# Gate stage of a decoder step on one core: selection parts regrouped, one-hots carried across blocks, low parts one group later, and the result stored in eight transfers

## The chip, the cores and the metric

The kernel runs on one core of one Trainium2 chip. The metric is device time in microseconds of one execution of the whole program, the median over runs. Times inside the program are counted from the first instruction of one profiled execution.

## The reference, cut to what matters

Two trunk layers of a decoder, for 544 tokens (512 of a prompt, 32 of a sample group) of width 1024. Each layer ends with a product-key retrieval over 128 x 128 experts of one neuron each:

```
q  = (xb @ w_q).reshape(blk, 8, 2, 128)
sc = einsum('nhpd,hpkd->nhpk', q, sub_keys)
sv, si = top_k(sc, 16)
cand = sv[:, :, 0, :, None] + sv[:, :, 1, None, :]
fv, fi = top_k(cand, 16);  eidx = take_along_axis(cidx, fi);  gate = softmax(fv)
act = gelu(einsum('nd,nhed->nhe', xb, u_tab[eidx]))
y   = einsum('nhe,nhed->nd', gate * act, v_tab[eidx])
```

So each token picks 8 x 16 experts with a gate each, and the result is the gated sum of the picked rows of v_tab.

## The kernel before, in words

**Dense tokens and lone tokens.** For the first 384 tokens (three blocks of 128) the kernel does not gather. It computes all 16384 units for them in 128 tiles (`units(e)`, L866: 24 matmuls of 384 columns, each weight in a high and a low part), multiplies the GELU of a tile by a dense gate matrix and multiplies that by the tile of v_tab (`values(e)`, L880). The other 160 tokens gather their rows by indirect DMA.

**The gate stage.** Ahead of the values the kernel must build the gate matrix: for each token a 128 x 128 matrix that holds its 128 gates at (first key, second key). It is a product of two one-hot matrices: `oh2` (VectorE, L1600) and `oh1` (five columns on VectorE, L1605, three on ScalarE, L1084 and L1089, written as an absolute distance and a Relu). TensorE multiplies them for eight tokens at a time, `gate_group(l, g)` (L849): 48 groups a layer, 16 a block. ScalarE evacuates each group into `stage` (`stage_group`, L1147: L1162, and L1156 in two halves for the first of eight groups). After every eight groups SyncE writes `stage` to DRAM in two transfers of 2 MB (`write_gates`, L447), and the first evacuation of the next eight waits for them. I call eight groups that share one filling of `stage` a half.

**What runs between the groups.** `TILES_AFTER` says after which groups one or two of the unit tiles come (after groups 1, 3, 5, 7 of every eight). For each, ScalarE has a step (`tile_step`, L1134): it rounds a later tile to its high part (`hi`, L1035, three tiles ahead) and takes the GELU of the tile before (L1124). VectorE's step makes the low part of the same later tile (`low`, L1614) and waits for ScalarE's high part. SyncE loads the next tile into a buffer when the low part of its earlier tenant is made.

**Selection.** While the groups of block n run, VectorE selects the experts of block n+1 in fifteen parts (`select`, L1504; parts 6 to 14 are comparisons, products and sums over 50 candidates at L1553, L1562, L1569). ScalarE adds the exponentials (`select_exp`, L1109). Then TensorE transposes the three lists (`choice`, L837) and ScalarE copies them to `slT` (L1170, L1173): only then can the one-hots of block n+1 begin (`onehots`, L1075 on ScalarE and L1591 on VectorE). In block 2 VectorE selects for both groups of lone tokens, thirty parts.

**The order on each engine** is written out by hand, and each engine works strictly in that order. VectorE per group q: the one-hots of this group; part q-1 of the selection of the next block; the low parts of the tiles that come after the group before. ScalarE per group: the one-hots of the next group; the evacuation of this group; the steps of the tiles after it. At a block's end ScalarE has no next group to prepare: it evacuates group 15, takes the steps, waits for the lists, copies them, and makes the one-hots of group 0 of the next block. TensorE transposes the lists after group 15 and one unit tile. A group needs both engines' one-hots and the evacuation of the group before the last; VectorE's one-hots need the group before the last multiplied, for their buffer.

**The end.** The last layer's outputs are transposed and added to `xt` by VectorE in nine adds (L1693, L1697). ScalarE waits for all and stores `xt` in one transfer (L1423).

Of the kernel before, what the change touches and what calls it, by code (L numbers as in the profile page):

```python
# [28 lines left out]
P = 128  # L29
D = 1024  # L30
KC = D // P
# [15 lines left out]
ND, NDB = 384, 3  # L47
DENSE, LONE = (0, 1, 2), (4, 3)
# [9 lines left out]
N_EXP = 256  # L58
# [50 lines left out]
TILES_AFTER = [{1: 1, 3: 1, 5: 1, 7: 2}.get(_g % 8, 0) for _g in range(ND // 8)]  # L109
TILES_AFTER[3] = TILES_AFTER[19] = TILES_AFTER[35] = 2  # L110
TILES_AFTER[47] = 0
TILES_BEFORE = [FRONT + sum(TILES_AFTER[:_g]) for _g in range(ND // 8)]
SEL_ORDER = DENSE + LONE
SEL_QUANTA = [(0,), (1, 2), (3, 4, 5), (6, 7), (8,), (9, 10), (11,), (12, 13), (14,)]
EXP_BEFORE = {3: 0}
ACT_OH = 3


ROW_SLOTS = 5
# [84 lines left out]
def build(nc, xT, stream, utab, vtab, params, consts, mconsts, reset, keysT, kcacheT, vcache, kvcache_n, state_h, convT,  # L204
          yT, kwin_p, vwin_p, hs_p, cb_p, kwin_s, vwin_s, hs_s, cb_s):
    ctx = ExitStack()
    with ctx:
# [7 lines left out]
        xt = sb("xt", [P, KC, NT])  # L215
# [186 lines left out]
        s_out = sem("outputs_written")  # L402
# [162 lines left out]
        s_ya = sem("expert_out_added")  # L565
# [42 lines left out]
        def _(pe):  # L608
# [254 lines left out]
            def experts(l):  # L863
# [33 lines left out]
                i = FRONT  # L897
                for g in range(ND // 8):
                    gate_group(l, g)
                    for m in range(TILES_AFTER[g]):  # L900
                        units(i)
                        i += 1
                        if g % 16 == 15 and m == 0:
                            choice(l, g // 16 + 1)
                for i in range(i, AHEAD):
                    units(i)
# [119 lines left out]
        def _(act):  # L1026
# [48 lines left out]
            def onehots(l, n, q):  # L1075

                e = (ND // 8) * l + n * 16 + q
                if n * 16 + q >= 2:
                    act.wait_ge(s_gm, e - 1)
                if e:  # L1080
                    act.wait_ge(s_oha, e)
                for j in range(ACT_OH):
                    c = 8 * q + j
                    ch.done(A.activation(dist[:, j, :], iota, ACT.Abs, scale=-1.0,  # L1084
                                         bias=slT[:, n % 2, 0, c:c + 1]))
                ch.sync()
                for j in range(ACT_OH):
                    c = 8 * q + j
                    m = A.activation(oh1[:, e % 2, j, :], dist[:, j, :], ACT.Relu,  # L1089
                                     scale=slT[:, n % 2, 3, c:c + 1], bias=slT[:, n % 2, 2, c:c + 1])  # L1090
                m.then_inc(s_oha, 1)
# [22 lines left out]
            def experts(l):  # L1114
# [50 lines left out]

                for i in range(FRONT):
                    tile_step(i)
                for n in DENSE:
                    act.wait_ge(s_selT, NDB * l + n + 1)
                    ch.done(A.activation(slT[:, n % 2, 0:3, :], PB[0][:, 0, 0:3 * P].rearrange("p (i r) -> p i r", i=3),  # L1170
                                         ACT.Copy))
                    ch.sync()
                    A.activation(slT[:, n % 2, 3, :], PB[0][:, 0, 2 * P:3 * P], ACT.Copy, scale=-1.0)\  # L1173
                        .then_inc(s_slT, 1)
                    act.wait_ge(s_slT, NDB * l + n + 1)
                    onehots(l, n, 0)
                    for q in range(16):
                        if q + 1 < 16:
                            onehots(l, n, q + 1)
                        stage_group(n, q)  # L1180
                        if q == 6 and n + 1 < NDB:
                            select_exp(l, n + 1)
                        if n + 1 == NDB and q in (4, 11):
                            select_exp(l, NDB + q // 11)
                        for m in range(TILES_AFTER[16 * n + q]):
                            tile_step(TILES_BEFORE[16 * n + q] + m)
# [232 lines left out]
            retrieval(1)  # L1419
            experts(1)  # L1420

            act.wait_ge(s_ya, 2 * (KC + 1))
            act.dma_start(yT.rearrange("(k p) n -> p k n", p=P), xt[:]).then_inc(s_out, 16)  # L1423
            act.wait_ge(s_out, 16 * (2 + 4 + 9 + 1))


        @block.vector
        def _(dve):
# [180 lines left out]
            def experts(l):  # L1609
# [47 lines left out]
                def tile_step(i):  # L1657
                    for j in range(ready_by(i - 1) if i else 3, ready_by(i)):
                        low(t0 + j)
# [7 lines left out]
                for n in DENSE:  # L1667
                    for q in range(16):
                        g = 16 * n + q
                        onehots(l, n, q)  # L1670
                        if n + 1 < NDB and q >= 1:
                            select(l, n + 1, q - 1)
                        if n + 1 == NDB and q >= 1:
                            for part in (2 * q - 2, 2 * q - 1):
                                select(l, NDB + part // NPART, part % NPART)
                        if g:
                            for m in range(TILES_AFTER[g - 1]):
                                tile_step(TILES_BEFORE[g - 1] + m)
                n_row = 0
                for i in range(TILES_BEFORE[-1], N_EXP):  # L1680
                    tile_step(i)
                    if i >= AHEAD - 1 and tile_at(i + 1)[1]:
                        gated_lo(V_SEQ[tile_at(i + 1)[2]])
                    while n_row < rows_by(i):
                        row(n_row)
                        n_row += 1
                    if i >= AHEAD - 3 and tile_at(i + 3)[1]:
                        gate(V_SEQ[tile_at(i + 3)[2]])
# [480 lines left out]
```

## Time and profile before

| what | us |
|---|---|
| median of three runs | 3515.59 |
| lowest and highest of them | 3514.22, 3519.91 |
| the profiled execution, its own time | 3519.11 |
| its span, first to last instruction | 3517.3 |

The profiled execution is 3.5 us above the median, and 1.8 us of it lie around the span. TensorE is busy for 3210.1 us (91%), VectorE for 2725.2 (77%), ScalarE for 1476.8 (42%). These shares are means over very different stages; the gate stages, two of some 300 us, are the part that the change touches, with the last 8 us of the program. In the timeline a row is a start, a duration, an engine, a line and an operation; the bracket at its end tells how long the engine had been idle and who released it.

### The profile page before, as it was taken

What the parts mean: (1) busy time and instruction counts of PE and PEld (TensorE: products, weight loads), DVE (VectorE), ACT (ScalarE), POOL (GpSimd) and SP (SyncE); (2) the same over time, 40 slices, a digit from 0 to 9 for tenths busy, and PEclk for the clock granted to TensorE, in tenths of its full rate; (3) what the DMA queues carried; (4) which work ended last, traced back from release to release, by engine and by line L of the source; (5) the groups of instructions that cost most, each with busy time, mean ns of one, the idle gap of its engine ahead of it and who ended that gap; (6) DMA issues with size and microseconds to landing.
All of it is one profiled execution on the core that took longest, in us unless ns stands there. A gap on an engine that the chain in (4) does not pass through costs nothing.

```text
span 3517.3 us, 48746 instructions
## 1 busy us (share of the span) xinstructions
PE 3210.1 (91%) x18193; PEld 2925.0 (83%) x18193; DVE 2725.2 (77%) x5276; ACT 1476.8 (42%) x2305; POOL 1189.7 (34%) x766
## 2 busy tenths in 40 slices
PE   6898699888899999999968969998879999999998
PEld 6787699888788888888858568988868888888887
DVE  5555268887788888888858855798878888888887
ACT  3653223888533333333323132268864333333332
POOL 2221330000155555555533032100004555555553
PEclk9997899999899999999989979999989999999999
DMA  3111223444699999999942061244449999999997
GB/s 114 54 61 46 78 79 91 148 177 177 228 381 368 369 359 361 368 359 363 367 149 72 1 89 57 70 154 147 178 181 372 378 358 366 366 356 370 361 360 254
DMA packets 424987, 807.81 MB, mean 230 GB/s; under 512 B 233952, under 2 KB 259104, under 8 KB 421280
## 3 DMA queue, kind: packets, MB, share of 16 engines
q1 hardware_dynamic: 318960, 454.23, 38.5%
q0 software_dynamic: 94560, 344.45, 26.3%
q10 hardware_dynamic: 11232, 6.01, 1.3%
q8 instruction: 145, 2.38, 0.3%
q14 instruction: 90, 0.74, 0.1%
HBM read 729.52 MB, written 76.08 MB: 229 GB/s over the span
## 4 chain that ended last, share of the span: by engine, by line
PE 71%; DVE 16%; DMA 5%; ACT 5%; issue 3%; POOL 0%; SPq 0%; DVEq 0%; ACTq 0%; POOLq 0%
PE bank L888 30%; PE bank L876 21%; PE bank L629 14%; DVE cv L1949 3%; DMA gate_matrix<-stage 2%; DVE ring L1614 2%; PE bank L859 2%; DVE oh L1605 1%; DVE oh L1600 1%; DVE pick L1562 1%; PE bank L617 1%; DVE pick L1553 1%; DVE eidx L1569 1%; PE bank L771 1%; ACT oh L1089 1%
## 5 line engine op out<-in xcount | busy, mean ns | idle before, releaser
L876 PE MATMUL bank<-hh,ring 128*128 128x384 f32 x4096 | 1101.8, 342 | 24.1 <-ACT ga L1124 14.9
L1614 DVE TENSOR_TENSOR ring<-raw,ring 128x1024 fp32r<-128x1024 f32 x506 | 616.9, 1221 | 284.4 <-ACT ring L1035 283.5
L2002 POOL DMA_INDIRECT rows<-in_utab,gidx x320 | 451.0, 1409 | 1122.4 <-ACT stage L1162 697.1
L888 PE MATMUL bank<-ring,wh 128*128 128x512 f32 x3072 | 828.3, 391 | 0.9 <-DVE wl L1632 0.9
L876 PEld LDWEIGHTS bank<-hh,ring 128*128 128x128 f32 x4096 | 753.9, 191 | 34.6 <-issue 11.5
L1035 ACT ACTIVATE ring<-raw 128x1024 fp32r<-128x1024 f32 x598 | 622.4, 1053 | 231.5 <-DMA raw<-in_stream 90.3
L876 PE MATMUL bank<-hl,ring 128*128 128x384 f32 x2048 | 692.7, 338 | 0.0
L888 PEld LDWEIGHTS bank<-ring,wh 128*128 128x128 f32 x3072 | 574.3, 188 | 112.4 <-DVE ring L1614 1.2
L2002 POOL DMA_INDIRECT rows<-in_vtab,gidx x320 | 492.5, 1539 | 367.1 <-DVE acc L1654 314.3
L629 PE MATMUL bank<-hh,ring 128*128 128x272 f32 x2752 | 497.1, 300 | 67.4 <-DVE hl L1445 50.6
L1124 ACT ACTIVATE ga<-bank 128x384 f32<-128x384 f32 x256 | 124.6, 487 | 979.0 <-PE bank L876 967.0
L629 PEld LDWEIGHTS bank<-hh,ring 128*128 128x128 f32 x2752 | 412.2, 197 | 81.1 <-issue 50.2
L888 PE MATMUL bank<-ring,wl 128*128 128x512 f32 x1536 | 473.1, 389 | 0.0
L1983 POOL TENSOR_TENSOR ring<-raw,ring 128x1024 fp32r<-128x1024 f32 x92 | 223.0, 2431 | 702.8 <-ACT ring L1035 585.4
L1654 DVE SCALAR_TENSOR_TENSOR acc<-rows,wv,acc 128x1024 f32<-128x1024 f32 x316 | 404.4, 1280 | 11.9
L876 PEld LDWEIGHTS bank<-hl,ring 128*128 128x128 f32 x2048 | 390.9, 191 | 6.1
L1646 DVE CUSTOM_DVE_ANT_0 rows<-rows,htok 128x1024 f32<-128x1024 f32 x320 | 381.5, 1218 | 0.0
L888 PEld LDWEIGHTS bank<-ring,wl 128*128 128x128 f32 x1536 | 288.3, 188 | 64.1
L859 PE MATMUL bank<-oh 128*128 128x128 f32 x1536 | 212.9, 299 | 106.7 <-DVE oh L1605 90.8
L859 PEld LDWEIGHTS bank<-oh 128*128 128x128 f32 x1536 | 201.4, 211 | 118.1 <-DVE oh L1605 109.5
L629 PE MATMUL bank<-hl,ring 128*128 128x272 f32 x1376 | 294.9, 297 | 0.0
L629 PEld LDWEIGHTS bank<-hl,ring 128*128 128x128 f32 x1376 | 227.7, 198 | 0.0
(300 smaller groups left out, 2978.9 us busy)
## 6 DMA issues: line engine op xcount, KB each, us to landing
raw<-in_stream SPq DMA_DIRECT2D x342, 512.0 KB, 5.3
raw<-in_vtab SPq DMA_DIRECT2D x256, 512.0 KB, 7.6
gate_matrix<-stage SPq DMA_DIRECT2D x24, 2048.0 KB, 10.1
gt<-gate_matrix SPq DMA_DIRECT2D x256, 192.0 KB, 9.3
units_ahead<-ga SPq DMA_DIRECT2D x96, 192.0 KB, 4.1
gv<-units_ahead SPq DMA_DIRECT2D x96, 192.0 KB, 8.2
rows<-in_utab,gidx POOLq DMA_INDIRECT x320, 8.0
rows<-in_vtab,gidx POOLq DMA_INDIRECT x320, 7.8
```

The source lines that it names most:

```text
L629: m = T.matmul(PA[t % 2][:, a, 0:HALF], w[:, ring_slot(t), k * P:(k + 1) * P], h[:, k, a * HALF:(a + 1) * HALF], start=(k == 0 and i == 0) ...
L859: m = T.matmul(PA[e % 2][:, i // 4, (i % 4) * P:(i % 4 + 1) * P], oh2[:, e % 2, i, :], oh1[:, e % 2, i, :], start=True, stop=True)
L876: m = T.matmul(PB[1][:, (e + 1) % 2, 0:ND], w[:, ring_slot(t), k * P:(k + 1) * P], h[:, k, 0:ND], start=(k == 0 and i == 0), stop=(k == KC ...
L888: m = T.matmul(psum[c][:, a, :], w[:, v_n % WSLOT, c * P:(c + 1) * P], v[:, ring_slot(t), 512 * a:512 * a + 512], start=(v_n == 0 and i == ...
L1035: A.activation(ring_hi[:, ring_slot(t), :], raw[b][:], ACT.Copy).then_inc(s_hi, 1)
L1124: A.activation(ga[:, e % ASLOT, :], PB[1][:, (e + 1) % 2, 0:ND], ACT.Gelu).then_inc(s_ga, 1)
L1614: V.tensor_tensor(ring_lo[:, ring_slot(t), :], raw[raw_buffer(t)][:], ring_hi[:, ring_slot(t), :].bitcast(F32), ALU.subtract).then_inc(s_l ...
L1646: V.tensor_tensor_reduce(out=rows[:, slot, :], in0=rows[:, slot, :], in1=htok[b][:, :], scale=1.0, scalar=0.0, op0=ALU.mult, op1=ALU.add, ...
L1654: V.scalar_tensor_tensor(out=acc[b][:, :], in0=rows[:, slot, :], scalar=wv[b][:, j:j + 1], in1=acc[b][:, :], op0=ALU.mult, op1=ALU.add).th ...
L1949: tap = V.scalar_tensor_tensor(out=cv[:, m, 0:NP], in0=up[:, m, i:i + NP], scalar=w, in1=cv[:, m, 0:NP], op0=ALU.mult, op1=ALU.add)
L1983: nc.gpsimd.tensor_tensor(ring_lo[:, slot, :], raw[buf][:], ring_hi[:, slot, :].bitcast(F32), ALU.subtract).then_inc(s_lo, 1)
L2002: nc.gpsimd.indirect_dma_start(out=rows[:, g % ROW_SLOTS, :], out_offset=None, in_=vtab if is_v else utab, in_offset=bass.IndirectOffsetOn ...
```

## The change

`SEL_AT` gives VectorE a new place for each part of the selection of the next block: parts 0 to 14 now stand behind the one-hots of groups 1 to 12 (two parts each in groups 2, 3 and 4), and none behind groups 13 to 15. `choice` moves from group 15 to group 13 of a block. ScalarE copies the lists ahead of its one-hots of group 15, and makes the one-hots of group 0 of the next block ahead of the evacuation of group 15. VectorE's low parts of the tiles after group g stand behind group g+2 and no longer g+1. The result goes out in eight transfers of 272 KB, each as soon as its add is done.

```diff
+LISTS_AT = 13
+SEL_AT = {1: (0,), 2: (1, 2), 3: (3, 4), 4: (5, 6), 5: (7,), 6: (8,), 7: (9,), 8: (10,), 9: (11,), 10: (12,),
+          11: (13,), 12: (14,)}
...
-                        if g % 16 == 15 and m == 0:
+                        if g % 16 == LISTS_AT and m == 0 and g // 16 + 1 < NDB:
                             choice(l, g // 16 + 1)
...
-                for n in DENSE:
+                def token_lists(n):
                     act.wait_ge(s_selT, NDB * l + n + 1)
...
-                    onehots(l, n, 0)
+
+                token_lists(0)
+                onehots(l, 0, 0)
+                for n in DENSE:
                     for q in range(16):
+                        if q == LISTS_AT + 1 and n + 1 < NDB:
+                            token_lists(n + 1)
                         if q + 1 < 16:
                             onehots(l, n, q + 1)
+                        elif n + 1 < NDB:
+                            onehots(l, n + 1, 0)
                         stage_group(n, q)
...
-            act.wait_ge(s_ya, 2 * (KC + 1))
-            act.dma_start(yT.rearrange("(k p) n -> p k n", p=P), xt[:]).then_inc(s_out, 16)
-            act.wait_ge(s_out, 16 * (2 + 4 + 9 + 1))
+            for k in range(KC):
+                act.wait_ge(s_ya, (KC + 1) + k + 2)
+                act.dma_start(yT[k * P:(k + 1) * P, :], xt[:, k, :]).then_inc(s_out, 16)
+            act.wait_ge(s_out, 16 * (2 + 4 + 9 + KC))
...
                         onehots(l, n, q)
-                        if n + 1 < NDB and q >= 1:
-                            select(l, n + 1, q - 1)
+                        if n + 1 < NDB:
+                            for part in SEL_AT.get(q, ()):
+                                select(l, n + 1, part)
...
-                        if g:
-                            for m in range(TILES_AFTER[g - 1]):
-                                tile_step(TILES_BEFORE[g - 1] + m)
+                        if g >= 2:
+                            for m in range(TILES_AFTER[g - 2]):
+                                tile_step(TILES_BEFORE[g - 2] + m)
                 n_row = 0
-                for i in range(TILES_BEFORE[-1], N_EXP):
+                for i in range(TILES_BEFORE[-2], N_EXP):
                     tile_step(i)
```

## Rows read from the trace of the kernel before

**Rows 1.** The page's first line.
```profile
span 3517.3 us, 48746 instructions
```

**Rows 2.** Windows, layer 0, six halves: length, then busy PE, PEld, DVE, ACT, POOL; PEclk.
```profile
618.80:663.00 44.20, 37.54 (x248) 36.60 (x248) 39.46 (x146) 40.03 (x71) 0.00 (x0) 0.96 0.33 115
663.00:708.90 45.90, 37.18 (x246) 36.03 (x245) 40.76 (x62) 37.80 (x63) 0.00 (x0) 0.96 0.46 171
708.90:760.60 51.70, 44.83 (x281) 43.62 (x280) 41.96 (x147) 44.55 (x81) 0.00 (x0) 0.93 0.46 166
760.60:807.90 47.30, 37.23 (x246) 36.08 (x245) 40.76 (x62) 37.85 (x63) 0.00 (x0) 0.96 0.46 166
807.90:860.80 52.90, 44.19 (x278) 42.81 (x277) 40.79 (x124) 45.77 (x82) 0.00 (x0) 0.94 0.44 162
860.80:918.70 57.90, 42.02 (x249) 40.88 (x248) 51.40 (x127) 39.55 (x66) 0.00 (x0) 0.82 0.37 136
```

**Rows 3.** The same windows in layer 1: the first half, and the sum of six.
```profile
2319.40:2365.20 45.80, 39.07 (x248) 38.19 (x248) 39.45 (x146) 40.35 (x73) 0.00 (x0) 0.93 0.33 111
...
sum 299.00, PE 241.13 PEld 234.46 DVE 255.12 ACT 245.87 POOL 0.00; mean PE 40.19 PEld 39.08 DVE 42.52 ACT 40.98 POOL 0.00
```

**Rows 4.** Waits of VectorE in layer 0's gate stage: us in total, times, longest.
```profile
DVE ring L1614 <- ACT ring L1035: 33.9, 15, 5.9
DVE oh L1600 <- ACT slT L1173: 10.4, 2, 5.2
```

**Rows 5.** Waits of VectorE in layer 1's gate stage.
```profile
DVE ring L1614 <- ACT ring L1035: 30.9, 14, 6.0
```

**Rows 6.** Waits of ScalarE in layer 0's gate stage.
```profile
ACT stage L1162 <- PE bank L859: 27.2, 17, 7.4
ACT stage L1156 <- DMA gate_matrix<-stage: 14.9, 6, 3.5
```

**Rows 7.** Timeline of ScalarE: a step, one-hots, an evacuation, the next one-hots.
```profile
629.15 1.07 ACT L1035 ACTIVATE ring<-raw 128x1024 fp32r<-128x1024 f32 x1
...
630.49 0.97 ACT L1084 ACTIVATE dist<-con,slT 128x128 f32<-128x128 f32 x3
...
632.67 1.90 ACT L1162 ACTIVATE stage<-bank 128x1024 f32<-128x1024 f32 x1
634.37 0.94 ACT L1084 ACTIVATE dist<-con,slT 128x128 f32<-128x128 f32 x3
```

**Rows 8.** Timeline of ScalarE: the step after group 7, and group 8's second half evacuation.
```profile
662.77 1.09 ACT L1035 ACTIVATE ring<-raw 128x1024 fp32r<-128x1024 f32 x1
...
674.74 1.12 ACT L1156 ACTIVATE stage<-bank 128x512 f32<-128x512 f32 x1 [1.64 <-DMA gate_matrix<-stage]
```

**Rows 9.** Timeline of ScalarE: a table load for the exponential, and the copies of the lists.
```profile
657.25 1.28 ACT L1112 ACT_TABLE_LOAD   x1
...
712.48 0.48 ACT L1170 ACTIVATE slT<-bank 128x384 f32<-128x384 f32 x1
712.99 0.28 ACT L1173 ACTIVATE slT<-bank 128x128 f32<-128x128 f32 x1
```

**Rows 10.** Timeline of VectorE: part 2's first instruction, the one-hots behind it, a low part.
```profile
633.81 0.08 DVE L1532 MATCH_VALUE_LOAD fi<-fv,cand 128x8 f32 x1
...
636.69 1.21 DVE L1600 TENSOR_TENSOR oh<-con,slT 128x1024 f32<-128x1024 f32 x1
...
851.22 1.23 DVE L1614 TENSOR_TENSOR ring<-raw,ring 128x1024 fp32r<-128x1024 f32 x1 [5.94 <-ACT ring L1035]
```

**Rows 11.** Timeline of the program's end: the eight adds, and the store's issue.
```profile
3504.94 4.87 DVE L1697 TENSOR_TENSOR xt<-xt,bank 128x512 f32<-128x512 f32 x8 [0.56 <-PE bank L929]
...
3509.84 0.38 ACTq L1423 DMA_DIRECT2D out_yT<-xt  x1
```

**Rows 12.** DMA issues: KB each, median us from issue to landing.
```profile
gate_matrix<-stage SPq DMA_DIRECT2D x24, 2048.0 KB, 10.1
...
out_s_s<-scr POOLq DMA_DIRECT2D x4, 256.0 KB, 2.7
```

## The prediction

> **What bounds the kernel now.** The change touches two gate stages and the last 8 us, so I read those and leave the page's means aside. First the windows by halves [rows 2, 3]: in the first five halves VectorE and ScalarE are each busy for 38 to 46 us of 44 to 53, and TensorE, whose busy time includes slow matmuls, for 37 to 45. No engine fills the stage; VectorE and ScalarE are idle for 4 to 12 us in every half, and the engines hand this idle time to each other. The last half differs: VectorE is busy for 51.40 of 57.90, as two selections lie in block 2.
>
> Second, the waits. VectorE loses 33.9 us to ScalarE's high parts and 10.4 us to the lists at two block boundaries, 44.3 us in layer 0 [rows 4]; in layer 1 the first of these is 30.9 [rows 5], and the boundaries come to about the same. This is what the change attacks: the low part moves behind a later group, where the high part should be there, and the lists come two groups early. But ScalarE has waits of its own: 27.2 us for TensorE's groups, and 14.9 us for the writes of the gate matrix [rows 6]. The second kind is not touched. Group 8's second half was evacuated only at 674.74, when the write had landed, 12.0 us after the evacuation of group 7 ended at about 662.77 [rows 8]. `stage` has a single buffer, so this loop (evacuate eight groups, write, wait) runs through every half. It is the loop I cost by: what VectorE saves is worth only what ScalarE's order of work lets through.
>
> **The loop of one half, worked out.** Prices [rows 7]: ScalarE's one-hots of a group 632.67 - 630.49 = 2.18; an evacuation 634.37 - 632.67 = 1.70; a step 630.49 - 629.15 = 1.34. From the end of one half's last evacuation to that of the next, with ScalarE never waiting for another engine, I get: the write 12.0; the second half evacuation 1.1 [rows 8]; seven one-hots and seven evacuations 7 x 3.88 = 27.2; and steps. The two steps and one set of one-hots that come right after the evacuation lie beside the write. Half by half, before in brackets [rows 2]:
> - Half 0 (44.2): no write ahead. VectorE now does parts 1 and 2 ahead of group 3's one-hots. Part 2 takes 636.69 - 633.81 = 2.9, and a low part of 1.2 leaves this place [rows 10]: 0 to 1.7 us later, as a wait leaves too; I take 1.0, between the ends. 45.2.
> - Halves 1 and 3 (45.9, 47.3): 12.0 + 1.1 + 27.2 + 3 x 1.34 + lists 0.8 [rows 9] = 45.1. Seven one-hots include those of group 0 of the next block, which the old order had outside; they and the lists are a cost of 2.2 + 0.8, paid out of waits for TensorE.
> - Half 2 (51.7): four steps 5.4 and a table load 1.3 [rows 9]; and where two unit tiles follow group 19, ScalarE still waits for TensorE. The mean such wait is 27.2 / 17 = 1.6 [rows 6]; I count two. 12.0 + 1.1 + 27.2 + 5.4 + 1.3 + 3.2 = 50.2.
> - Half 4 (52.9): the same with both table changes inside: 51.5.
> - Half 5 (57.9): VectorE bounds it. Its low parts waited up to 5.94 us, just ahead of this half [rows 10]; if they don't, it comes down to its own busy time, 51.4.
>
> The sum is 45.2 + 45.1 + 50.2 + 45.1 + 51.5 + 51.4 = 288.5 against 299.9, a gain of 11.4 us. In layer 1 the first half goes from 45.8 to 46.8 and the other five are alike: 290.1 against 299.0 [rows 3], a gain of 8.9. Together 20.3 us, a quarter of VectorE's waits of some 85.
>
> **What is moved, and what hides it.** The low parts come one group, about 6 us, later. TensorE needs a low part three steps after its high part; a half has five or six steps, so three are some 25 us, and two groups of delay leave over 10. SyncE's load of the next tile is issued behind the low part, so it is late by a group too, and is needed four steps on: over 20 us, against 10.1 for even the largest transfer of the stage [rows 12]. I cost both at nothing; without that cover each late tile would hold TensorE for up to a group. The new wait for the lists stands on ScalarE behind the step after group 13; queued behind it are the one-hots and the evacuation that TensorE needs for groups 15 and 16. Bounds: nothing, if the transposes are done, to a unit tile of TensorE's work; the mean wait for TensorE, 1.6 [rows 6], is nearest, and I let the waits that leave before groups 14 and 15 pay for it. No queue carries more transfers in the stage. What is late next is the write: with TensorE ahead, ScalarE should stand longer before each second half evacuation.
>
> **The result's store.** Before, the store was issued at 3509.84 and the span ends at 3517.3, so the tail is 7.5 us [rows 1, 11]. Eight adds take 4.87 us, 0.61 each; the nearest store of the size, 256 KB, lands in 2.7 us [rows 12]. If transfers overlap, seven are under way when the last add ends. The move of 2176 KB took 7.5 less that first 2.7, so some 0.68 per transfer (an estimate from these rows): a transfer falls 0.07 behind an add, 0.5 in all. End: 3509.84 + 2.7 + 0.5 = 3513.0, a gain of 4.3; I write 4.4, as the first has a head start. Bounds: 0 and 4.8. The eight issues, 0.38 each [rows 11], lie between the adds.
>
> Here a rule speaks against the change. The gate's writes show overlap: two of 2048 KB, 10.1 each, are both done 12.0 after their cause [rows 8, 12]. The Trainium skill (DMA: Bandwidth & Descriptors, "Anatomy of one DMA" and "Bandwidth") has a fixed cost of about 2.0 us in every transfer and asks for batches of 1 MiB or more. By its figures a 272 KB transfer takes an estimated 2.6 us, in line with the 2.7 of the row, and eight in a row would cost 21 us in place of the tail. The two writes speak for overlap, so the sum stays.
>
> **Sum.** 20.3 + 4.4 = 24.7 us off the profiled execution's 3519.1: 3494.4. That execution lies 3.5 above the median of the runs, so I forecast 3491 us as a median.
>
> **Rivals**, on the same median basis.
> 1. The stage keeps its length: ScalarE's loop has no slack of the kind I count, and VectorE's waits only change their name, from high parts to TensorE's groups. For it: ScalarE's work is moved, not removed. Against: the last half is VectorE's own. Only the store gains: 3511. Chance 0.10.
> 2. Slower: the lists and the one-hots of the next block now stand in front of group 15's evacuation, and that starts the write. If ScalarE didn't wait there before, each of four boundaries pays 0.8 + 2.2 = 3.0 us [rows 7, 9] and the write lands later; with no gain in the other halves, 12.0 - 4.4 = 7.6 us more: 3523. It decides if halves 1 and 3 come out above 45.9 and 47.3. Against it: 17 waits for TensorE in a layer [rows 6]. Chance 0.06.
> 3. VectorE is the bound throughout, and a stage falls to its busy time of 255.1 [rows 3], some 44 us a layer: 3519.1 - 88 - 4.4 - 3.5 = 3423. Against: the 12 us write in each half. Chance 0.04.
> 4. The eight transfers run one behind the other: 8 x 2.7 = 21.6 from the first add's end at 3505.6 [rows 11, 12], so the end comes 9.9 later, not 4.4 earlier: 3505. This is where the skill's fixed cost, paid in series, would lead. Chance 0.02.
>
> **How the numbers follow.** The forecast has 0.78. Its ends: if each write holds ScalarE as its longest wait shows, 3.5 and not 1.6 [rows 6, 8], ten halves lose 1.9 each and the gain falls to 5.7, 3510; if the waits for TensorE in halves 2 and 4 go as well (12.8) and half 0 costs nothing (2.0), it grows to 39.5, 3476. I take 3474 to 3510; rivals 1, 2 and 3, together 0.20, lie outside. A measurement of this kernel can tell about 0.2%, 7 us, from no change. Faster by more: 0.75 of the forecast's 0.78, rivals 3 and 4: 0.81. Within: rival 1 and 0.03: 0.13. Slower: rival 2, 0.06.
>
> **What would show it.** Right: VectorE's waits for `slT` are gone and those for high parts nearly so, with waits for TensorE's groups in their place; ScalarE's waits for the gate write grow from 14.9 to some 25 us a layer; the halves read about 45, 45, 50, 45, 52, 51; the last store is issued near the last add and the tail is about 3 us. Wrong: a wait of TensorE for low parts of unit tiles; a write that lands later than 12 us after its evacuation; halves 1 and 3 longer than before; a last half still near 58; stores that end 2.7 apart.

## The result and the profile after

| | before | after |
|---|---|---|
| median, 14 runs each | 3518.99 | 3512.85 |
| lowest, highest | 3511.81, 3524.75 | 3506.67, 3518.92 |
| profiled execution | 3519.11 | 3514.9 |

All in us. The ratio is 0.9982, its 95% interval 0.9974 to 0.999. The change is faster by 6.1 us, and the forecast was 24.6 (3491 against 3515.59). Of 20.3 us expected from the gate stages nothing came that can be told from zero; the 4.4 expected from the store did.

The page's first line, [rows 1] before:

```profile
span 3513.1 us, 48753 instructions
```

The store first. The timeline of the end, against [rows 11]:

```profile
3504.88 4.87 DVE L1709 TENSOR_TENSOR xt<-xt,bank 128x512 f32<-128x512 f32 x8 [0.56 <-PE bank L932]
...
3505.60 4.52 ACTq L1434 DMA_DIRECT2D out_yT<-xt  x8
```

The eight issues run beside the eight adds, and the last is out at 3510.12. From the last add's end (3504.88 + 4.87 = 3509.75) to the end of the span it is 3.4 us, where it was 7.5: a gain of 4.1. The span is 4.2 shorter in all. So the rest of the program, the two gate stages with it, is as long as it was.

The windows of layer 0's six halves (length, then busy PE, PEld, DVE, ACT, POOL, then PEclk, DMA share, GB/s), against [rows 2]. Here a half ends with its last evacuation, and the first begins with ScalarE's first one-hot (half 0 before, 44.2 in [rows 2], is 45.2 by this measure):

```profile
620.80:668.60 47.80, 40.63 (x258) 39.74 (x257) 47.66 (x150) 41.22 (x74) 0.00 (x0) 0.93 0.34 113
668.60:714.50 45.90, 39.79 (x246) 39.14 (x245) 38.76 (x71) 40.52 (x71) 0.00 (x0) 0.89 0.47 171
714.50:767.30 52.80, 43.93 (x286) 43.00 (x284) 46.61 (x140) 41.49 (x73) 0.00 (x0) 0.97 0.44 162
767.30:815.70 48.40, 39.92 (x249) 39.46 (x250) 37.58 (x81) 40.55 (x72) 0.00 (x0) 0.89 0.44 162
815.70:868.80 53.10, 42.14 (x265) 40.65 (x264) 37.21 (x107) 42.55 (x74) 0.00 (x0) 0.94 0.44 161
868.80:919.00 50.20, 39.22 (x249) 38.42 (x249) 47.92 (x120) 39.53 (x66) 0.00 (x0) 0.93 0.39 146
```

The last half has lost over 7 us, as forecast; the other five are as long as before or longer. Behind them comes a stretch that the prediction did not look at. I call it the handover: from the last evacuation's end to the first value tile on TensorE. It was 31.6 us in layer 0 and 31.5 in layer 1; it is 36.1 and 34.3.

The waits in layer 0's gate stage (us in total, times, longest), against [rows 4, 6], for VectorE, TensorE and ScalarE. They are taken from 600 to 925 us; by this window, which reaches a little further than that of [rows 4], VectorE's wait for high parts before the change is the first line:

```profile
DVE ring L1614 <- ACT ring L1035: 35.0, 16, 5.9
```

```profile
DVE oh L1611 <- PE bank L862: 28.3, 12, 4.2
DVE ring L1625 <- ACT ring L1038: 13.3, 6, 4.6
...
PE bank L862 <- ACT oh L1092: 22.5, 7, 4.6
PE bank L862 <- issue: 12.7, 6, 2.8
PE bank L862 <- DVE oh L1616: 9.7, 5, 3.1
...
PE bank L879 <- DVE ring L1625: 0.2, 1, 0.2
...
ACT stage L1159 <- DMA gate_matrix<-stage: 16.8, 5, 4.5
ACT stage L1159 <- PE bank L862: 15.1, 5, 4.5
ACT stage L1165 <- PE bank L862: 14.5, 8, 2.9
```

VectorE's waits for the lists are gone and those for high parts are down from 35.0 to 13.3. But 28.3 us of waits for TensorE's groups have come: 41.6 in all, against 45.4. The groups themselves waited for VectorE's one-hots before:

```profile
PE bank L859 <- DVE oh L1605: 43.9, 19, 5.9
PE bank L859 <- ACT oh L1089: 7.2, 2, 4.6
```

Now they wait for ScalarE's: 22.5 against 7.2. Another 12.7 us stand under "issue", where the profile shows no releaser; before it was 1.4. What was short has moved from VectorE to ScalarE, and there to the gate write: six of the seven waits for ScalarE's one-hots end within 9 us after an evacuation that had stood for the write, and the one-hots stand behind that evacuation.

### The profile page after: what moved, and what is told of

It is laid out like the page before. It is cut to its first block, busy times and chain, and to the rows that moved or that the text cites. A ratio compares the mean times of both kernels' runs of the same rounds, so it can differ in the third digit from the quotient of the medians.

```text
span 3513.1 us, 48753 instructions
## 1 busy us (share of the span) xinstructions
PE 3216.4 (92%) x18193; PEld 2934.8 (84%) x18193; DVE 2722.6 (77%) x5276; ACT 1474.4 (42%) x2305; POOL 1190.2 (34%) x766
## 4 chain that ended last, share of the span: by engine, by line
PE 74%; DVE 12%; ACT 6%; DMA 4%; issue 3%; POOL 0%; SPq 0%; DVEq 0%; ACTq 0%; POOLq 0%
PE bank L891 30%; PE bank L879 22%; PE bank L632 14%; DMA gate_matrix<-stage 2%; DVE cv L1961 2%; PE bank L862 2%; ACT oh L1092 1%; ACT dist L1087 1%; PE bank L620 1%; DMA units_ahead<-ga 1%; PE bank L774 1%; DVE ring L1625 1%; ACT stage L1165 1%; DVE pick L1573 1%; DVE eidx L1580 1%
## 5 line engine op out<-in xcount | busy, mean ns | idle before, releaser
L879 PEld LDWEIGHTS bank<-hh,ring 128*128 128x128 f32 x4096 | 755.9, 191 | 48.4 <-issue 31.4
L632 PEld LDWEIGHTS bank<-hh,ring 128*128 128x128 f32 x2752 | 412.2, 197 | 81.1 <-issue 50.5
L1665 DVE SCALAR_TENSOR_TENSOR acc<-rows,wv,acc 128x1024 f32<-128x1024 f32 x316 | 404.5, 1280 | 11.9
L632 PE MATMUL bank<-hl,ring 128*128 128x272 f32 x1376 | 295.1, 297 | 0.0
```

The lines of the kernel that those rows point to most:

```text
L632: m = T.matmul(PA[t % 2][:, a, 0:HALF], w[:, ring_slot(t), k * P:(k + 1) * P], h[:, k, a * HALF:(a + 1) * HALF], start=(k == 0 and i == 0) ...
L879: m = T.matmul(PB[1][:, (e + 1) % 2, 0:ND], w[:, ring_slot(t), k * P:(k + 1) * P], h[:, k, 0:ND], start=(k == 0 and i == 0), stop=(k == KC ...
L1665: V.scalar_tensor_tensor(out=acc[b][:, :], in0=rows[:, slot, :], scalar=wv[b][:, j:j + 1], in1=acc[b][:, :], op0=ALU.mult, op1=ALU.add).th ...
```

## The experiments

The halves below run from evacuation to evacuation as above, in us, read from each kernel's ScalarE timeline; each experiment is named by the label of its expectation. Ratios are to the kernel before, from the medians of runs made together with its own.

| kernel | layer 0: halves 0 to 5 | sum | handover | layer 1: sum | handover | ratio |
|---|---|---|---|---|---|---|
| before | 45.2 45.9 51.6 47.3 52.9 57.9 | 300.9 | 31.6 | 299.6 | 31.5 | 1 |
| after | 47.8 45.9 52.8 48.4 53.1 50.2 | 298.1 | 36.1 | 296.3 | 34.3 | 0.9982 |
| e1_out8 | 46.8 45.9 50.4 48.4 54.0 57.9 | 303.5 | 31.6 | 299.8 | 31.4 | 0.9983 |
| e2_write_first | 47.7 45.8 52.7 48.4 53.1 50.2 | 297.9 | 35.3 | 295.1 | 33.6 | 0.9978 |
| e3_low_as_before | 50.0 47.8 54.5 49.3 54.6 58.2 | 314.5 | 31.1 | 310.8 | 31.4 | 1.005 |
| e4_no_carry | 47.9 44.3 50.5 45.6 53.6 51.9 | 293.8 | 34.5 | 292.5 | 35.8 | 0.995 |
| e5_last_low_early | 48.0 45.0 50.8 46.7 52.2 52.3 | 295.0 | 31.1 | 294.0 | 31.3 | 0.9947 |
| e6_low_late_only | 45.2 43.5 54.5 44.9 55.5 52.4 | 296.0 | 33.5 | 292.5 | 34.3 | 0.9956 |
| e7_hold_loads | 47.9 43.4 50.6 45.6 52.4 51.1 | 291.0 | 36.5 | 289.8 | 34.7 | 0.9947 |
| e8_lists_after | 47.9 43.4 54.6 44.7 52.7 51.1 | 294.5 | 36.4 | 291.3 | 36.1 | 0.9954 |
| e9_both | 47.9 44.4 51.0 46.6 51.9 51.7 | 293.5 | 31.6 | 289.0 | 31.4 | 0.9927 |
| e10_spread | 45.3 43.5 51.0 46.6 53.7 51.7 | 291.8 | 31.6 | 286.9 | 31.5 | 0.9913 |
| e11_late_low_both | 45.2 42.8 53.2 44.7 54.1 51.1 | 291.2 | 31.1 | 292.1 | 31.4 | 0.9925 |
| e12_last_low | 47.9 45.8 51.9 47.2 53.1 50.2 | 296.2 | 30.7 | 294.1 | 31.2 | 0.9962 |

The first four take the change apart.

**The store alone**, on the kernel before:

```diff
-            act.wait_ge(s_ya, 2 * (KC + 1))
-            act.dma_start(yT.rearrange("(k p) n -> p k n", p=P), xt[:]).then_inc(s_out, 16)
+            for k in range(KC):
+                act.wait_ge(s_ya, (KC + 1) + k + 2)
+                act.dma_start(yT[k * P:(k + 1) * P, :], xt[:, k, :]).then_inc(s_out, 16)
```

> The kernel before with the eight transfers alone. Theory (the store is what the change gained; the gate stage and what follows it net to nothing): the tail from the last add to the end falls from 7.5 to about 3.4 us, the time by about 4 us, ratio to before 0.9988, as much as the whole change within its interval. Rival (the gate stage did gain some 7 us, as the halves of the changed kernel add up): this kernel stays at least 3 us above the changed one.

Measured: 3513.79, ratio 0.9983 [0.9974, 0.9992]. The store alone gives as much as the whole change, and its tail too is 3.4 us. What is left for the gate stage is zero within the interval, some 3 us, and the question is which of its parts cancel.

This kernel's gate stages are those of the kernel before. Yet four halves of layer 0 differ from its row by 1.1 to 1.6 us, and the sum by 2.6. So much can two executions differ, and a single difference of that size in the table shows nothing by itself; the handovers of the two agree within 0.1.

**The gate write ahead of the tile load** in SyncE's queue, from the changed kernel:

```diff
-                    if i + 7 < N_EXP:
-                        load_expert(l, i + 7)
...
+                    if i + 7 < N_EXP:
+                        load_expert(l, i + 7)
```

> The changed kernel, with SyncE issuing a half's gate write ahead of the tile load that it had ahead of it. Theory (in the last half SyncE stands at that load until VectorE makes the low part, now one group later behind the last two selection parts, so the last write goes out late and behind a load): the write is issued 0.2 us after the last evacuation and not 2.1 (layer 0), the first value tile starts 32 us after that evacuation and not 36.3 (layer 0) or 34.4 (layer 1), and the time falls by 4 to 7 us, ratio to before about 0.9968. Rival (the queue behind the write is as long in any order, or TensorE's later work absorbs it): first value tile moves by under 1 us, no change of time.

Measured: 3511.55, 0.9978 [0.9969, 0.9987]; not told apart from the changed kernel, and the handover moved by under 1 us, as the rival had it. Why the handover stayed at 35.3 is told with the last low part below.

**The low parts back at the next group**, from the changed kernel:

```diff
-                        if g >= 2:
-                            for m in range(TILES_AFTER[g - 2]):
-                                tile_step(TILES_BEFORE[g - 2] + m)
+                        if g:
+                            for m in range(TILES_AFTER[g - 1]):
+                                tile_step(TILES_BEFORE[g - 1] + m)
...
-                for i in range(TILES_BEFORE[-2], N_EXP):
+                for i in range(TILES_BEFORE[-1], N_EXP):
```

> The changed kernel with the low parts one group after their tiles again, as before. Theory (the last half's gain, 57.9 to 50.2 and 52.4, comes from the later low parts, and so does the late last write): last half back to 55 to 58, VectorE's waits for high parts back to some 30 us a layer, first value tile 32 us after the last evacuation; in total within 3 us of the changed kernel. Rival (the earlier lists made the gain): last half stays near 51, the handover shortens, and it beats the changed kernel by 4 us or more.

Measured: 3536.54, 1.005 [1.0036, 1.0064], slower than before. Its waits of VectorE and TensorE in layer 0:

```profile
DVE ring L1625 <- ACT ring L1038: 54.6, 19, 7.5
...
PE bank L862 <- DVE oh L1616: 47.1, 16, 5.9
```

Without the late low parts the other edits make VectorE wait 54.6 us for high parts, more than the 35.0 of the kernel before, and TensorE's groups wait for VectorE again. The handover is back at 31.1 and 31.4. So the late low parts are what carries the change and also what lengthens the handover, and the rest of the stage's edits, without them, cost.

**The carry undone**: from the changed kernel, the next block's first one-hots stand behind evacuation 15 and its steps again; the lists stay early:

```diff
-                        elif n + 1 < NDB:
-                            onehots(l, n + 1, 0)
...
+                        if q == 15 and n + 1 < NDB:
+                            onehots(l, n + 1, 0)
```

> The changed kernel with the next block's first one-hots on ScalarE behind the steps after group 15, as before, and no longer ahead of that group's evacuation. Theory (ScalarE's work ahead of that evacuation only fills a wait for TensorE): halves 1 and 3 within 1 us of 45.9, time the same. Rival (the carry delays the evacuation and so the write): halves 1 and 3 shorter by 2 us, time lower by 4 us or more over four boundaries.

Measured: 3503.12, 0.995 [0.9937, 0.9964]: undoing the carry gains 0.32%, some 11 us, and the span is 9.0 shorter. ScalarE's timeline at the first block boundary shows how, first in the changed kernel, then without the carry:

```profile
710.55 0.94 ACT L1087 ACTIVATE dist<-con,slT 128x128 f32<-128x128 f32 x3
711.52 1.26 ACT L1092 ACTIVATE oh<-dist,slT 128x128 f32<-128x128 f32 x3
712.69 2.01 ACT L1165 ACTIVATE stage<-bank 128x1024 f32<-128x1024 f32 x1
...
722.80 1.09 ACT L1159 ACTIVATE stage<-bank 128x512 f32<-128x512 f32 x1 [2.28 <-PE bank L862]
728.41 1.04 ACT L1159 ACTIVATE stage<-bank 128x512 f32<-128x512 f32 x1 [4.52 <-DMA gate_matrix<-stage]
```

```profile
707.78 1.92 ACT L1165 ACTIVATE stage<-bank 128x1024 f32<-128x1024 f32 x1
710.04 2.06 ACT L1165 ACTIVATE stage<-bank 128x1024 f32<-128x1024 f32 x1 [0.33 <-PE bank L862]
711.87 1.08 ACT L1038 ACTIVATE ring<-raw 128x1024 fp32r<-128x1024 f32 x1
...
723.80 1.10 ACT L1159 ACTIVATE stage<-bank 128x512 f32<-128x512 f32 x1 [2.59 <-DMA gate_matrix<-stage]
```

With the carry, 2.2 us of one-hots stand between the last two evacuations. Without it the last evacuation waits for TensorE: 0.33 us at both boundaries of layer 0, 1.10 and 1.49 in layer 1. The carry fills this wait and is hidden no further, so the evacuation, and with it the gate write, comes 0.5 to 1.6 us later, some 4.5 us over the four boundaries. Behind the evacuation ScalarE waits for the write in either order (4.52 and 2.59): there the one-hots fit into the wait.

In the kernel before, the same evacuation had waited longer, 1.56 to 1.58 us at all four boundaries. ScalarE and TensorE in half 1 of layer 0, behind the write that it begins with:

```profile
687.85 2.03 ACT L1162 ACTIVATE stage<-bank 128x1024 f32<-128x1024 f32 x1 [0.91 <-PE bank L859]
693.80 1.92 ACT L1162 ACTIVATE stage<-bank 128x1024 f32<-128x1024 f32 x1 [0.51 <-PE bank L859]
703.42 1.92 ACT L1162 ACTIVATE stage<-bank 128x1024 f32<-128x1024 f32 x1 [0.33 <-PE bank L859]
704.83 2.05 PE L859 MATMUL bank<-oh 128*128 128x128 f32 x16 [1.45 <-DVE oh L1605]
706.91 2.03 ACT L1162 ACTIVATE stage<-bank 128x1024 f32<-128x1024 f32 x1 [1.58 <-PE bank L859]
```

ScalarE's four waits here come to 3.3 us, and to as much in the other halves 1 and 3 of both layers. The lists and the carry put 3.0 us of work into them: 0.5 us of waiting is left in half 1, and the half is 45.9 us long as before. So against the kernel before the moved work is hidden. But the last wait was for a group that itself waited for VectorE, and the late low parts alone (e6_low_late_only, below) bring it down to 0.31 to 0.50 us and make these halves 2.3 to 3.0 us shorter. The moved work uses up what the late low parts would give there.

Halves 1 and 3 are 5.7 us shorter without the carry over both layers, half 2 another 3.2; halves 4 and 5 together are 2.2 longer in layer 0 and 1.7 shorter in layer 1. The granted clock does not order these halves: half 1 of layer 0 is 45.9 us at a mean clock of 0.89 in the changed kernel and 45.8 at 0.96 in e12_last_low, which has the carry too.

The next four look at what else costs.

**The last low part early.** VectorE's low part of the tile after group 45 now stands behind group 47's one-hots and two long selection parts. The edit puts it ahead of these parts, in layer 0's last group and layer 1's; here on the kernel without the carry:

```diff
+                        if g == ND // 8 - 1:
+                            for m in range(TILES_AFTER[g - 2]):
+                                tile_step(TILES_BEFORE[g - 2] + m)
...
-                        if g >= 2:
+                        if 2 <= g < ND // 8 - 1:
```

> e4_no_carry with the one low part of the last group (group 47) ahead of the selection parts there, so that SyncE's tile load ahead of the last gate write goes out while the evacuation of group 47 still runs. Theory (the longer handover is one more tile load queued with the last write): first value tile 31.6 us after the last evacuation, as before, and not 34.5 or 35.8; time 5 to 7 us below e4, ratio to before about 0.9932. Rival (the handover is long because the gate stage ends earlier while the lone tokens' selection and the unit tiles don't): first value tile still 34 or more, time within 2 us of e4.

Measured: 3499.52, 0.9947 [0.9934, 0.9961]: not told apart from e4_no_carry by time, though the handover is back at 31.1 and 31.3, from 34.5 and 35.8; the halves are 1.2 and 1.5 us longer. The same edit alone on the changed kernel was therefore run as well:

> The changed kernel itself with only the low part of group 47 ahead of the selection parts there. Theory (the late tile load ahead of the last gate write costs the changed kernel 3 to 4.5 us a layer): first value tile 31 to 32 us after the last evacuation (36.1 and 34.3 in the changed kernel), time 5 to 8 us below it, ratio to before about 0.9962. Rival (TensorE catches up in the values): first value tile earlier, but time within 2 us of the changed kernel's 0.9982.

Measured: 3506.66, 0.9962 [0.9949, 0.9974], about 7 us under the changed kernel, with handovers of 30.7 and 31.2. The two intervals just meet; the handovers, 5.4 and 3.1 us shorter, are clear. With the carry undone as well (e5_last_low_early) the gain on the changed kernel is some 12 us in medians, less than 11 and 7 together; in spans it is 15.3, against 9.0 and 8.2. SyncE's DMA issues at the end of layer 0's stage (start, time of the issue) tell why. Before:

```profile
910.80 0.33 SPq L445 DMA_DIRECT2D raw<-in_stream  x1
918.73 0.80 SPq L450 DMA_DIRECT2D gate_matrix<-stage  x2
...
933.82 0.37 SPq L461 DMA_DIRECT2D gt<-gate_matrix  x1
```

After the change; the VectorE row is the low part that the load waits for:

```profile
919.40 1.22 DVE L1625 TENSOR_TENSOR ring<-raw,ring 128x1024 fp32r<-128x1024 f32 x1
...
920.65 0.33 SPq L448 DMA_DIRECT2D raw<-in_stream  x1
921.03 3.27 SPq L453 DMA_DIRECT2D gate_matrix<-stage  x2
...
938.16 0.37 SPq L464 DMA_DIRECT2D gt<-gate_matrix  x1
```

With the one low part moved (e12_last_low):

```profile
915.69 0.33 SPq L448 DMA_DIRECT2D raw<-in_stream  x1
918.75 0.79 SPq L453 DMA_DIRECT2D gate_matrix<-stage  x2
...
932.88 0.37 SPq L464 DMA_DIRECT2D gt<-gate_matrix  x1
```

The last evacuation ends at 919.17 after the change, but the write is issued only at 921.03: ahead of it in SyncE's queue stands the load of a tile whose buffer the low part frees at 920.62. The Trainium skill (DMA: Bandwidth & Descriptors, "Anatomy of one DMA — SWDGE (gpsimd) path") says that the DMA engines wait on no semaphore, and that a wait stands on the issuing sequencer ahead of dispatch; these rows agree. The issue of the write itself takes 3.27 us and not 0.80, and the first reload of the gate matrix follows 4.3 us later than before.

Layer 1 shows that this wait is not all of it. There the load was ready in time:

```profile
2616.81 0.33 SPq L448 DMA_DIRECT2D raw<-in_stream  x1
2617.19 0.91 SPq L453 DMA_DIRECT2D gate_matrix<-stage  x2
...
2633.51 0.37 SPq L464 DMA_DIRECT2D gt<-gate_matrix  x1
```

The write is issued 0.38 us after the evacuation, and still the reload, which waits for it, comes 16.7 us after the evacuation, where it was 13.9 before. So a tile load right ahead of the write goes with a late write even where it hardly holds up its issue.

That also explains e2_write_first. SyncE, ScalarE and TensorE in that kernel:

```profile
910.94 0.79 SPq L453 DMA_DIRECT2D gate_matrix<-stage  x2
912.38 0.33 SPq L448 DMA_DIRECT2D raw<-in_stream  x1
...
928.48 1.06 ACT L1038 ACTIVATE ring<-raw 128x1024 fp32r<-128x1024 f32 x1 [9.76 <-DMA raw<-in_stream]
...
930.86 0.66 PE L879 MATMUL bank<-hh,ring 128*128 128x384 f32 x1 [5.35 <-DVE ring L1625]
```

The write now goes out as soon as the evacuation has ended, and the load right behind it, as soon as the low part is made; but the load lands behind 4 MB of writing. By the order of loads and high parts it is this tile that ScalarE waits 9.76 us for, until 928.48, and TensorE then 5.35 us for its low part. Neither order in the queue brings the handover back; the early low part does.

**The late low parts alone**, with the store, on the kernel before: selection, lists and one-hots stay as they were.

> The kernel before with the eight transfers and the low parts one group later, and nothing of the earlier selection, lists or one-hots. Theory (late low parts make the gain of the last half; the selection done by group 12 only moves VectorE's work to where it is late, halves 0 and 2): last half 51 to 53, halves 0 to 4 as before or up to 1 us shorter each, handover 34 to 36, waits for the lists at two boundaries still 5 us; time 5 to 8 us below the store alone, ratio to before about 0.9963. Rival (late low parts need the earlier selection): last half 56 or more, time as with the store alone, 0.9983.

Measured: 3504.13, 0.9956 [0.9943, 0.9968], against 0.9983 for the store alone: some 9.5 us for an edit of one group index. Half 5 falls from 57.9 to 52.4, halves 1 and 3 by 2.4 each; halves 2 and 4 grow by 2.9 and 2.6. The handover grows by 1.9 and 2.8 here too. The late lists need not be why the two halves grow: VectorE waits 9.9 us for them, and 10.4 before. But SyncE issues a tile load just ahead of the write with which each of these halves begins, at the first block boundary so:

```profile
708.29 0.33 SPq L445 DMA_DIRECT2D raw<-in_stream  x1
708.68 0.89 SPq L450 DMA_DIRECT2D gate_matrix<-stage  x2
```

The evacuation that waits for the write then starts 14.2 and 13.7 us after the half's last one, where it was 11.7 and 12.2 before. At seven boundaries of e6_low_late_only and e11_late_low_both a tile load went out within 1 us of the evacuation's end, ahead of the write, and this time was 13.7 to 15.2 us; where no load stood there it was never above 13.9, in any kernel. It fits what layer 1's handover showed. No run moves these loads alone, so that they are the cause is not shown.

**Loads held until the write has landed**: on e4_no_carry, SyncE waits for the gate write before it goes on, except in the last half:

```diff
+                            if h + 1 < ND // 64:
+                                sp.wait_ge(s_gw[1], 16 * ((ND // 64) * l + h + 1))
```

> e4_no_carry with SyncE waiting for a half's gate write to land before it issues the next tile loads and unit writes (the last half excepted). Theory (the write lands 13.1 to 13.9 us after the evacuation, not 11.7, where tile loads are issued into it): the second half evacuation starts at most 12.0 us after the last one in all halves, each half that had 13 is 1.4 us shorter, time 3 to 6 us below e4. Rival (the write's own time varies, or the held unit writes stop ScalarE's GELU): 13 remains, or waits on units_ahead appear in the stage and the time rises.

Measured: 3501.24, 0.9947 [0.9933, 0.9961], not told apart from e4_no_carry, though the sums of the halves are 2.8 and 2.7 shorter. The time from a half's last evacuation to the one that waits for the write was 11.9, 13.1, 11.9 and 13.2 in layer 0; ahead of these, at the first, ScalarE did not wait for the write. So loads behind the write are not what makes it 13 in some halves.

**The lists late again**, on e4_no_carry: copied behind evacuation 15 and the steps, with `choice` and the selection still early.

> e4_no_carry with the lists copied behind the evacuation of group 15 and the steps, as before the change, while TensorE still transposes them at group 13. Theory (whatever stands on ScalarE ahead of the evacuation of group 15 delays the write): halves 1 and 3 shorter by another 0.8 to 1.5 us, time 2 to 5 us below e4. Rival (ScalarE waits there for TensorE anyway): no change, within 1 us.

Measured: 3502.65, 0.9954 [0.9942, 0.9967], the same time as e4_no_carry. Half 2 is 54.6 and not 50.5, and VectorE waits 19.7 us for the lists again; halves 1 and 3 are shorter by 0.9 in layer 0 and by 1.7 and 2.0 in layer 1. So the early lists pay in half 2 (4.1 and 3.5 us) and cost in halves 1 and 3, ahead of the boundaries. In half 4 they do not pay: it is 0.9 and 0.6 shorter with the late lists.

The last kernels put together what helped.

**Both**: no carry, the last low part early, loads held.

> e5_last_low_early and e7_hold_loads together: no carry ahead of the evacuation of group 15, the last low part early, tile loads held while a gate write is in flight. Theory (the two gains are in different stretches and add): halves as in e7 (about 48, 43.4, 50.8, 45, 52.5, 51), first value tile 31.3 us after the last evacuation and not 35 or 36, so 3 us a layer below either, ratio to before 0.993. Rival (what one gives the other takes): 0.9947 as either alone.

Measured: 3493.79, 0.9927 [0.9914, 0.9939].

**The selection spread**: as the one before, with no pair of parts until group 3:

```diff
-SEL_AT = {1: (0,), 2: (1, 2), 3: (3, 4), 4: (5, 6), 5: (7,), 6: (8,), 7: (9,), 8: (10,), 9: (11,), 10: (12,),
+SEL_AT = {1: (0,), 2: (1,), 3: (2, 3), 4: (4, 5), 5: (6,), 6: (7,), 7: (8,), 8: (9, 10), 9: (11,), 10: (12,),
```

> e9_both with parts 1 and 2 of the selection behind different groups again (2 and 3) and the pair moved to group 8. Theory (half 0 is longer, 48 against 45.2, because two parts stand ahead of group 3's one-hots): half 0 back to 46 or less, time 2 to 5 us below e9. Rival (any earlier selection makes VectorE late in half 0, wherever the pair stands): half 0 within 1 us of 48, time as e9.

Measured: 3490.49, 0.9913 [0.9898, 0.9927], the lowest median of all. Its first window in layer 0:

```profile
620.90:666.20 45.30, 38.73 (x262) 37.26 (x260) 45.20 (x149) 40.94 (x75) 0.00 (x0) 1.00 0.36 120
```

Half 0 is at 45.3 in both layers, from 47.8 and 47.9. VectorE is busy for 45.20 of it, and in the changed kernel for 47.66 of 47.80: it is the bound there. By these figures it is the amount of work in the half that counts, and not the place of parts 1 and 2: the new order has nine parts in half 0 where the changed kernel has ten, and the part that left has a product of 2.65 us.

**The late low parts with the last one early and loads held**, on the kernel before: none of the new selection, lists or carry.

> e6_low_late_only (store, late low parts, selection and lists as before the change) with the last low part early and the tile loads held. Theory (the earlier selection and lists give nothing net: they shorten halves 2 and 4 by what they cost in halves 0, 1 and 3): first value tile 31.3 us after the last evacuation, ratio to before 0.993, within 2 us of e9. Rival (the earlier selection is worth its place once the carry is gone): e9 is 4 us or more better.

Measured: 3492.2, 0.9925 [0.9912, 0.9938]. e9_both, e10_spread and e11_late_low_both are not told apart. So the early selection, the part of the change with the most lines, is not shown to bring anything; nor is it shown to bring nothing, as e11_late_low_both still has the tile loads ahead of the writes.

## Why the prediction was wrong

Its range ended at 3474 and 3510; the time is 3512.85. It gave 0.81 to faster by over 0.2%, and the change is faster by 0.18%. Its base, a median of three runs, was 3.4 us under that of 14: as a gain, 6.1 us is just more than the 5.6 of the range's slow end. That is no merit of the sum, of which 20.3 us did not come.

On the measure of the table, with half 0 forecast 1.0 above its row before, 21.6 us are missing over both layers: 7.3 in the handover, 5.7 in halves 1 and 3, 4.3 in half 2, 2.4 in half 4 and 2.1 in half 0, while half 5 is 0.2 shorter than forecast. Step by step:

- **The store** (4.4): right. 4.1, and the eight transfers overlap; in series they would have ended later than the one did. From the first issue (3505.60) to the end of the span it is 7.5 us. The Trainium skill (DMA: Bandwidth & Descriptors, "Anatomy of one DMA — SWDGE (gpsimd) path") puts a fixed cost of about 2.0 us into a transfer that GpSimd issues; eight in series would be an estimated 16 us by it. These transfers go out on ScalarE's queue, and the trace has no room for eight such costs.
- **Which waits go**: right in kind. The lists' is gone, the high parts' is down by 21.7 us to 13.3, and waits for TensorE's groups stand in their place.
- **"SyncE's load ... late by a group too ... I cost both at nothing"**: this step failed, for SyncE. The cover for TensorE held inside the stage: its wait for a low part is 0.2 us. But the prediction asked only who needs the tile, and not what stands behind the load in the queue. There the last gate write stood, and the handover grew by 4.5 and 2.8; e12_last_low takes all of it away and gives some 7 us back.
- **"A cost of 2.2 + 0.8, paid out of waits for TensorE"**: paid it was, 3.0 us out of 3.3, but the term was too small. Halves 1 and 3, forecast 45.1, came out at 45.9 and 48.4 (45.9 both in layer 1), 5.7 us more in all. The step did not ask what else would have shortened these waits: the late low parts alone make the same halves 2.3 to 3.0 us shorter (e6_low_late_only), and without the carry the changed kernel gains some 11 us.
- **Half 0** (1.0, from bounds of 0 and 1.7): 2.6 in layer 0 and 1.5 in layer 1, of which the scatter of a half may be part. The step was wrong in kind: it priced only the pair of parts ahead of group 3. The change puts ten parts into this half where seven stood, VectorE's busy time in layer 0's window of it goes from 39.46 [rows 2] to 47.66 us, and that fills the half.
- **Halves 2 and 4** (50.2 and 51.5): 52.8 and 53.1, and in layer 1 51.9 and 52.3, 6.7 us more in all. The waits for TensorE behind the write that were counted, 3.2 us a half, are about right: 2.9 to 4.2.
- **The write, 12.0 in every half** [rows 8]: read from one of ten. From evacuation to evacuation it was 11.7 to 13.2 before already. After the change it is 13.7, 13.1, 13.2 and 13.2 in layer 0, and 11.7, 11.7 and 13.9 in layer 1, where ScalarE waited for it. That is some 4 us of the missing gain in halves 2 to 4 of layer 0, and nothing in those of layer 1.
- **Half 5** (51.4): 50.2 and 52.4, but in part by luck. VectorE's own busy time in it, which was to be the bound, is 47.92 and 49.41 us.
- **"ScalarE's waits for the gate write grow from 14.9 to some 25"**: wrong. They are 16.8 in layer 0, and 9.9 in layer 1. TensorE was not ahead: its groups now wait for ScalarE's one-hots.
- **Rival 1** gave 3511 and is nearest in time. Half of it is shown: VectorE's waits changed their name. Its reason, that the loop has no slack, fell: the loop can be shorter, as e10_spread shows by 9.1 and 12.7 us of halves, once the costs above are out.
- **Rival 2** looked at the right place, the work in front of evacuation 15, under a condition that does not hold: ScalarE did wait there. Its sign, halves 1 and 3 above 45.9 and 47.3, shows once in four, at 48.4, and e1_out8 with the old stage has 48.4 too. What that work costs shows only against a kernel without it.

In spans: from the first one-hot to the first value tile the two layers changed by +1.6 and -0.7 us, the tail by -4.1 and all else by -1.0, together -4.2.

What stays open: why a gate write with no tile load right ahead of it holds its half for 11.4 to 13.9 us in different halves. Holding the loads behind it did not even it out. That held loads save time is not shown by themselves either, only within e9_both to e11_late_low_both.

## What to carry to other kernels

Before work is moved ahead of an instruction, read the wait of that very instruction, what caused the wait, and what the instruction's end starts. Here 3.0 us of work filled waits of 3.3 that another part of the same change could have taken out, in front of a 4 MB write. When a buffer is freed later, look at what stands in the transfer queue behind the load that waits for it, not only at who needs the load. And run each part of a change alone: here one group index and the store gave more than the whole.

## What the runs showed of the hardware that was not expected

A load issued just behind the gate write is late by the write, on the same queue: in e2_write_first ScalarE waited 9.76 us for a tile. And a 512 KB load just ahead of the write goes with a late write: 13.7 to 15.2 us at seven boundaries, 11.4 to 13.9 at the others where ScalarE waited for it. Eight stores of 272 KB, issued some 0.6 us apart, ended 3.4 us after the last add; the one store of all took 7.5. The 14 runs of the kernel before spread over 12.9 us, 0.4%, and a half of the same stage differed by up to 1.6 us between two executions, so that a difference under 0.2% needs several boundaries that agree, or a wait that is seen to come or go.
